# A hybrid attention and MLP layer on eight cores: w_down rounded into scratch memory early, w_up loaded in 32 pieces

**Profile.** The page is one execution under the profiler, slowest core; times in us unless marked ns, Lnnn a source line. Parts: engine busy times, 40 slices in busy tenths (PEclk is TensorE's granted clock), DMA queues, the critical chain, the costliest instruction groups (busy, mean ns, idle before and its releaser), DMA issues.

```text
span 2478.9 us, 43505 instructions; the slowest of 8 cores (2457.3 to 2478.9 us)
## 1 busy us (share of the span) xinstructions
PE 2375.2 (96%) x13820; PEld 1168.0 (47%) x14080; DVE 1273.9 (51%) x2257; ACT 929.7 (38%) x1966; POOL 590.5 (24%) x671
## 2 busy tenths in 40 slices
PE   6999999999999999999979999899999999999999
PEld 3554444445555555445444444344444444444444
DVE  5776666667775466456558987422231313222131
ACT  5665555556655555555431111221120302112020
POOL 3662061601100232333237766200000000000000
PEclk9999999999999999999989999999999999999999
DMA  7775556775778998799999999972021120202110
GB/s 235 182 191 103 128 128 149 148 146 122 144 127 199 195 215 174 175 232 221 207 223 300 318 324 309 264 144 77 26 60 43 43 85 10 77 19 67 35 34 34
DMA packets 370897, 366.41 MB, mean 148 GB/s; under 512 B 229300, under 2 KB 309428, under 8 KB 367828
## 3 DMA queue, kind: packets, MB, share of 16 engines
q1 hardware_dynamic: 334228, 284.95, 44.3%
q0 software_dynamic: 36448, 78.66, 16.9%
HBM read 222.43 MB, written 141.62 MB: 147 GB/s over the span
## 4 chain that ended last, share of the span: by engine, by line
PE 75%; SPq 8%; DMA 7%; ACT 4%; issue 3%; DVE 2%; POOL 0%; ACTq 0%; DVEq 0%; POOLq 0%
PE p_b L1197 18%; PE p_b L1186 18%; PE p_b L1106 14%; PE p_b L1149 8%; PE p_b L1146 6%; PE p_b L1161 4%; PE p_b L934 3%; PE p_b L981 2%; PE p_b L1173 2%; SPq L1746 2%; DMA y<-t_xr 2%; SPq L1735 2%; DVE t_stb L1392 1%; SPq L1731 1%; SPq L1744 1%
## 5 line engine op out<-in xcount | busy, mean ns | idle before, releaser
L1106 PE MATMUL p_b<-t_wt,t_hT 128*128 128x512 bf16 x2001 | 443.1, 379 | 3.7 <-DVE t_gk L1405 0.8
L1186 PE MATMUL p_b<-t_h2Tt,t_wup 128*128 128x512 bf16 x2008 | 441.4, 379 | 5.1 <-DMA t_h2Tt<-sH 1.6
L1197 PE MATMUL p_b<-t_wdn,t_upT 128*128 128x512 bf16 x2006 | 441.0, 379 | 2.2
L1346 ACT ACTIVATE t_rl<-p_b 128x512 f32<-128x512 f32 x256 | 152.7, 597 | 672.8 <-PE p_b L1186 669.1
L1149 PE MATMUL p_b<-t_hT,t_wt 128*128 128x512 bf16 x1478 | 354.0, 384 | 12.0 <-ACT t_tgb L1310 9.0
L1570 DVE TENSOR_TENSOR t_upT<-t_rl 128x512 bf16<-128x512 f32 x256 | 177.1, 692 | 272.1 <-ACT t_rl L1346 272.1
L1186 PEld LDWEIGHTS p_b<-t_h2Tt,t_wup 128*128 128x128 bf16 x2048 | 200.2, 98 | 245.1 <-issue 3.9
L1197 PEld LDWEIGHTS p_b<-t_wdn,t_upT 128*128 128x128 bf16 x2048 | 200.4, 98 | 241.6
L1106 PEld LDWEIGHTS p_b<-t_wt,t_hT 128*128 128x128 bf16 x2048 | 199.5, 98 | 235.7 <-issue 2.3
L1576 DVE TENSOR_TENSOR t_x<-p_b,t_x 128x512 f32<-128x512 f32 x64 | 44.3, 692 | 392.2 <-PE p_b L1197 392.2
L1149 PEld LDWEIGHTS p_b<-t_hT,t_wt 128*128 128x128 bf16 x1536 | 144.0, 99 | 155.9 <-issue 16.8
(11 more groups left out here) (114 smaller groups left out, 2432.7 us busy)
## 6 DMA issues: line engine op xcount, KB each, us to landing
sGT<-t_gob POOLq DMA_DIRECT2D x192, 128.0 KB, 5.3
t_gr<-sGT SPq DMA_DIRECT2D x64, 384.0 KB, 12.8
t_xt<-x SPq DMA_DIRECT2D x32, 512.0 KB, 5.0
t_xr<-x SPq DMA_DIRECT2D x32, 512.0 KB, 15.3
y<-t_xr SPq DMA_DIRECT2D x32, 512.0 KB, 13.5
t_x<-y SPq DMA_DIRECT2D x32, 512.0 KB, 5.3
y<-t_x SPq DMA_DIRECT2D x32, 512.0 KB, 3.2
sKB<-t_sst SPq DMA_DIRECT2D x96, 128.0 KB, 2.6
```

Of the source, the lines that this page charges most:

```text
L1106: h = pe.matmul(bank[b][:, 0:n], lhsT=src[:, kc, 128 * u.s:128 * u.s + 128], rhs=w[:, kc, 0:n], start=kc == 0, stop=kc == 7)
L1186: h = pe.matmul(bank[b][:, :], lhsT=wup[:, kc, c * 128:(c + 1) * 128], rhs=h2Tt[t % 2][:, kc, :], start=kc == 0, stop=kc == 7)
L1197: h = pe.matmul(bank[b][:, :], lhsT=upT[:, c, s * 128:(s + 1) * 128], rhs=wdn[:, c, half * 512:(half + 1) * 512], start=c == 0, stop=c == 31)
L1346: act.activation(out=rl[n % 2][:], in_=bank[n % 3][:, :], func=AF.Relu).then_inc(s_relu, 1)
```

**Old kernel.**

- median of 3 runs (lowest, highest): 2481.45 us (2470.75, 2912.93)
- the profiled execution's own time: 2479.96 us
- span of its slowest core: 2478.9 us (cores 2457.3 to 2478.9)
- TensorE busy with matmuls: 2375.2 us, 96%
- VectorE, ScalarE, GpSimd busy: 1273.9, 929.7, 590.5 us
- moved by DMA: 366.41 MB, mean 148 GB/s
- HBM read, written: 222.43 MB, 141.62 MB
- chain that ended last: PE 75%, SyncE queue 8%, DMA 7%, ACT 4%

**Computes.**

```python
h = rms_norm(x, g_mix)
proj = h @ w_in                       # q, k, v of branches A and B, q of M, gate logits
oa = banded_attention(...)            # branch A
ob = dilated_attention(...)           # branch B
om = memory_attention(...)            # branch M
y_br = jnp.einsum('nsbc,bcd->nsbd', branches, w_branch)
gates = sigmoid(gate_logits + b_gate)
x = x + jnp.sum(gates * y_br, axis=2) @ w_out
h2 = rms_norm(x, g_mlp)
x = x + jnp.square(relu(h2 @ w_up)) @ w_down      # w_up 1024 x 4096, w_down 4096 x 1024
```

**Patch.** Sixteen more DMAs of the GpSimd queue, during the projections, round w_down from fp32 into bf16 scratch memory (256 rows each). The loads of w_down into SBUF read that scratch memory instead of the fp32 input, in the same 16 transfers at the same places. Each quarter of w_up is loaded in eight pieces of 128 rows, 32 in all; the 16 pieces of the first half are spread over merge steps 43 to 63, and the 16 of the second half are issued one after each of up blocks 0 to 15 of the first token group. The pieces of blocks 4 to 15 stand in the SyncE queue behind the transposing load of the second group's h2.

```diff
-UP_STEPS = (45, 51, 57, 60)
+UP_FIRST = 42
...
+    WD = dt_s("sWD", [4096, D])
...
         late_p = {132 + 12 * i: i for i in range(14)}
+        late_p.update({114 + 12 * i: 26 + i for i in range(16)})
...
-                if m in UP_STEPS:
-                    put("upload", UP_STEPS.index(m))
+                if m >= UP_FIRST:
+                    for p in range(16 * (m - UP_FIRST) // (n_m - UP_FIRST), 16 * (m + 1 - UP_FIRST) // (n_m - UP_FIRST)):
+                        put("upload", p // 8, p % 8)
...
                 if t == 0 and c == 0:
                     put("h2n", n_rows - 1)
                     put("h2store", n_rows - 1)
+                if t == 0 and c < 16:
+                    put("upload", 2 + c // 8, c % 8)
...
-                    q.wait_ge(s_wup[c // 8], 16)
+                    q.wait_ge(s_wup[c // 8], 128)
...
+                    else:
+                        r0 = 256 * (i - 26)
+                        pool.dma_start(out=WD[r0:r0 + 256, :], in_=w_dn_d[r0:r0 + 256, :]).then_inc(s_late[1], 16)
...
-                                   in_=w_dn_d[256 * i:256 * (i + 1), :].rearrange("(c p) n -> p c n", p=128)
+                                   in_=WD[256 * i:256 * (i + 1), :].rearrange("(c p) n -> p c n", p=128)
...
-                    q.wait_ge(s_late[1], 160)
+                    q.wait_ge(s_late[1], 416)
...
-                    i, = key
+                    i, kc = key
...
-                    sp.dma_start(out=wup[:, :, 1024 * i:1024 * (i + 1)],
-                                 in_=WU[:, 1024 * i:1024 * (i + 1)].rearrange("(kc p) n -> p kc n", p=128)
-                                 ).then_inc(s_wup[i], 16)
+                    sp.dma_start(out=wup[:, kc, 1024 * i:1024 * (i + 1)],
+                                 in_=WU[128 * kc:128 * (kc + 1), 1024 * i:1024 * (i + 1)]).then_inc(s_wup[i], 16)
```

More of the change, by code:

```diff
@@ L1608, in gpsimd_program @@
                         pool.dma_start(out=WBR[r0:r0 + 256, :], in_=w_br_d[r0:r0 + 256, :]).then_inc(s_late[1], 16)
-                    else:
+                    elif i < 26:
                         r0 = 256 * (i - 22)
                         pool.dma_start(out=WOUT[r0:r0 + 256, :], in_=w_out_d[r0:r0 + 256, :]).then_inc(s_late[1], 16)
+                    else:
+                        r0 = 256 * (i - 26)
+                        pool.dma_start(out=WD[r0:r0 + 256, :], in_=w_dn_d[r0:r0 + 256, :]).then_inc(s_late[1], 16)
                 elif kind == "xn" and key[0] >= 1:
```

**Predicted.** Where the change acts, TensorE was taken as the bound, disturbed by DMA. Terms of -10 (merge stage), +2 (rounding) and +9 us (wait before block 16) gave +1 us; with earlier fast runs at 2471 and 2481, 2479 us, range 2460 to 2508.

**Effect.** Change in run time: +0.84%.

| | before | changed |
|---|---|---|
| median of 13 runs each | 2473.45 us | 2510.28 us |
| lowest | 2469.11 us | 2482.39 us |
| ratio to before | | 1.0084, 95% interval 1.0062 to 1.0106 |
| profiled execution | 2479.96 us | 2503.74 us |
| spans of the 8 cores, mean | 2465.7 us | 2485.8 us |

The kernel became slower by 0.84%, or some 21 us. Both medians include runs in which one half of the chip ran at a lower clock; without them they are 2471.93 and 2489.8 us, and the ratio, which is what the rest explains, leaves such runs out.

What follows compares the result with a forecast made beforehand.

Steps and rivals of the forecast that it cites:

- the reason that was given for the load's length: Second transposing load of h2, MLP's first blocks: held 36.18 us because fp32 reads of w_down fill the DMA engines.
- the sum: Whole kernel against before: -10 us merge stage, +2 us rounding, +9 us wait, or +1 us.
- The merge stage's gain: End of the merge stage, 1500 to 1600 us: lighter DMA load removes some 10 us of TensorE's idle time.
- the idle time of 17 us: TensorE between 1500 and 1600 us: about 17 us is the most a lighter DMA load can give back.
- The rounding during the projections: Projections: rounding w_down adds 24 MB of DMA traffic, put at 2 us.
- The wait before block 16: MLP's first up stage: third quarter of w_up lands near 1628, block 16 due near 1619, about 9 us wait.
- The estimate of 14 us: SyncE queue, MLP's first blocks: second transposing load's hold falls to about 14 us as w_down's fp32 reads are halved.
- The tail: MLP's first blocks: hold stays 36 us, block 16 36 us late, about 2532 us; chance 0.05 for over 2% slower.
- the dip of the clock: After the idle time before block 16, in the slower case of about 2532 us: the clock dips; no separate size given.

**Why the prediction was wrong.**

The prediction was 2479 us with a range of 2460 to 2508 us, no change to speak of; measured were 2510.28 us and a ratio of 1.0084, a slowdown of about 21 us. The place of the wait was right: it comes before up block 16, behind the second transposing load. The size of that term was not, and the reason that was given for the load's length does not hold in the changed kernel. The median lies only 2.28 us above the range; the clearer miss is +21 us against the kernel before, where the sum had +1.

**Main cause.** Up block 16 of the first token group is the first that needs the third quarter of w_up. Half of that quarter's pieces stand in the SyncE queue behind the load that transposes the second token group's h2, and this load is slow while w_down's loads are in flight. TensorE stands before block 16 for 17.5 to 37.8 us on the eight cores, mean 26.5 us. With w_down's loads held until block 16 had run, the wait was 0 on all cores and the kernel took 0.9973 of the time before; with the load put behind the pieces instead, the wait was 5.4 us and the ratio 1.0038, and the down stage then waited 7.2 us for w_down. With w_down's scratch memory but w_up in its four transfers, there was no wait and the ratio was 1.0002; with the pieces but w_down read as fp32, the wait was 29.7 us and the ratio 1.0099.

**The merge stage's gain: about right.** I expected 10 us from taking four of w_up's 8 MB out of the merge stage, less 2 us for the rounding before it, so a start of the MLP 8 us earlier. It starts 7.4 us earlier in the changed kernel (means of eight cores), 12.1 and 11.3 us earlier in the two variants that move only the transposing load, 6.7 us earlier with w_down's loads held back, and 10.7 us earlier with the pieces alone. In part this is luck: the idle time of 17 us that I started from was that of the slowest core, and the mean of the eight was 10.1 us. With w_down's scratch memory alone it starts 4.3 us earlier, little beside the spread of the cores (1562 to 1589 us).

**The rounding during the projections: right in size, not seen in kind.** I put 2 us on it. In the changed kernel TensorE waits a mean of 3.4 us (0 to 8.2) for staging buffers whose stores land late; before, and with the rounding left out, there are no such waits. In other kernels with the rounding a single core lost up to 18.6 us, and the time is that of the slowest core; but the kernel with those 18.6 us was also the fastest, 0.9973 of the time before. A cost of the rounding fits the kernel with the transposing load after everything else, whose waits in the MLP were short (5.0 us) and which took 1.0002 of the time before; it was not tested apart.

**The wait before block 16: the step that failed.** I counted a hold of 14 us and some 9 us from its end to the third quarter's landing, and so a wait of 9 us; it is 26.5 us. Counted from the MLP's start, means of the cores:

| | forecast | measured |
|---|---|---|
| second transposing load issued | 15 | 16.0 |
| its hold of the queue | 14 | 20.8 |
| from there to up block 16 | 9 | 17.7 |
| block 16 starts | 38 | 54.5 |

So 1 of the missing 17 us is in the issue, 7 in the hold, and 9 in what comes after the hold. The hold is not what decides. On core 2 it was only 7.90 us, below my 14, and TensorE still waited 17.47 us:

```profile
1592.46 7.90 SPq L1926 DMA_TRANSPOSE t_h2Tt<-sH  x1
1622.43 1.01 PE L1191 MATMUL p_b<-t_h2Tt,t_wup 128*128 128x512 bf16 x2 [17.47 <-DMA t_wup<-sWU]
```

What decides is when the load lands: 24.0 us after its issue on core 2, 24.0 to 43.8 us on the eight cores, mean 34.8. On every core block 16 starts 2.9 to 6.0 us after that.

The estimate of 14 us scaled the hold with w_down's bytes: its reads are halved, so the hold shrinks. Halving 36.18 us gives 18 us and not 14, and the bytes were not what mattered. DMA activity during the load in the kernel before (1615 to 1645 us) and in the changed one (1601 to 1623 us, core 0), each with packets, megabytes and share of the 16 engines' time:

```profile
q0 software_dynamic: 2119, 4.09, 91.6%
q1 hardware_dynamic: 2124, 0.54, 14.8%
```
```profile
q1 hardware_dynamic: 2572, 0.88, 71.1%
q0 software_dynamic: 436, 1.57, 46.5%
```

q1 is SyncE's queue with the 256-byte packets of the transposing load, q0 that of GpSimd with w_down. Before, the two queues take turns packet by packet (2119 and 2124). The load's 4096 packets must wait for as many of w_down, each 207 ns long (91.6% of 16 engines for 30 us, over 2119). The Trainium skill states this rule in "DMA: Bandwidth & Descriptors", section "Queues, rings and completion order": an engine round-robins between the queues that have work, at packet granularity; the trace agrees, by these two counts. Over 16 engines 4096 such turns make 53 us, if w_down's packets never run out; the load landed after 41.2.

In the changed kernel it is another regime. w_down comes in fewer and larger packets, so few of them stand between those of the load; but all packets are slow. One of the load takes 97 ns (71.1% of 16 engines for 22 us, over 2572) instead of 33 ns, and one of w_down 375 ns. With nothing beside it, in the kernel that issues the load after everything else (core 0, 6 us), the same load reads:

```profile
DMA packets 4128, 1.05 MB, mean 175 GB/s; under 512 B 4128, under 2 KB 4128, under 8 KB 4128
...
q1 hardware_dynamic: 4128, 1.05, 79.2%
...
t_h2Tt<-sH SPq DMA_TRANSPOSE x1, 6.1
```

That is 18 ns for a packet, and 6.1 us from issue to landing; in the changed kernel the landing takes 40.3 us. The load thus outlives its hold, and the four pieces behind it land late too. I had scaled the bytes, and had counted the pieces' landing as if the load were over when it let go of the queue. Why bf16 copies and the transposing load slow each other down so much was not settled. In these traces it came only with the two in flight at once, and it did not need w_up's pieces. With w_down's scratch memory alone the mean hold was only 7.5 us, but on core 7 of that kernel the two overlapped, a packet of the load took 82 ns (95.5% of 16 engines for 13 us, over 2417), and the load landed after 27.6 us. On core 2 w_down's packets were through after a short overlap; 3061 of the load's packets then ran in 2.7 us with no w_down packet beside them, at 290 GB/s, and it landed after 9.1 us. What sets how long the two overlap was not tested.

**The tail.** The strongest way to slower was that the load still holds the queue for 36 us, that block 16 waits 36 us and that the kernel takes about 2532 us. Of that time some 13 us must stand for the dip of the clock, since 2481 + 2 + 36 is 2519; the dip cost 2 us. The wait of 36 us came on one core (37.8 us) without a hold of 36 us, and the merge stage's gain paid part of it. With the mean wait of all cores in place of the 9 us, the sum would have read -10 + 2 + 26.5 + 2, or some 20 us slower, close to the 21 us measured.

**The clock.** In the idle time the granted clock falls (core 0; each line gives a stretch, its length, busy time and instructions of TensorE, its weight loads, VectorE, ScalarE and GpSimd, the granted clock, the DMA share and GB/s):

```profile
1597.00:1610.00 13.00, 11.40 (x53) 5.00 (x51) 5.54 (x8) 4.18 (x8) 2.89 (x4) 1.00 1.05 194
1610.00:1624.00 14.00, 0.00 (x0) 0.00 (x0) 0.00 (x0) 0.00 (x0) 0.00 (x0) 0.52 1.23 83
1624.00:1640.00 16.00, 0.00 (x0) 0.00 (x0) 0.00 (x0) 0.00 (x0) 0.00 (x0) 0.50 1.17 143
1640.00:1650.00 10.00, 9.32 (x35) 3.88 (x36) 2.08 (x3) 2.03 (x4) 1.45 (x2) 0.77 1.05 400
```

0.50 is the lower level, 1.2 GHz. When TensorE starts again it is still there (0.77 over the first 10 us, with matmuls of up to 631 ns instead of 379), and the sixteen blocks take 29.71 us instead of 27.8 us: 2 us on top of a wait, which the sum had left out.

**What to carry to other kernels.**

Before a load is placed behind others in an in-order DMA queue, look for the transfer ahead of it that holds the queue longest, and take its landing, not only its hold, from a stretch with the same traffic beside it, not a value scaled by bytes. A slow transfer that nobody waits for in a profile (here 36 us, with no cost) becomes the critical one as soon as something urgent is put behind it. Holding back the traffic beside it was the better cure here: 0.9973 of the time before with the order unchanged, against 1.0038 and 1.0002 with the slow transfer moved back.

**What the runs showed of the hardware.**

The load that transposes a group's h2 (1 MB) held the issuing queue for 3.9 to 4.3 us when it ran alone, and for 36.3 us on the mean beside the casting loads of w_down in GpSimd's queue. It lands later than it lets go of the queue: 6.1 us against 4.0 alone, 41.2 against 36.2 before, 40.3 against 26.5 in the changed kernel (core 0), and 24.0 against 7.9 (core 2). What stands behind it in the queue waits for the landing too. A plain transfer of 256 KB was issued in some 0.5 us where nothing slow stood ahead of it (four in 2.10 us), and in 1.6 us right behind the load (five in 7.98 us).

Beside plain bf16 loads of the GpSimd queue, the packets of the transposing load took up to five times as long (97 against 18 ns), and the DMA engines counted as full (share 1.23) while they moved 83 GB/s. In the same trace the engines moved 400 GB/s at a share of 1.05, so the share alone does not say how much is moved. Beside casting loads, with w_down read as fp32, the packets stayed at 33 ns, and the load only had to take turns.
